# Attention logits of two heads in turns on the two row halves of TensorE, with the output projection inside a task

## The edit

Group A's heads go two to a task, and A tasks alternate with B tasks: eight tasks a block. The logits of a task's two heads (or two maps) are issued in turns, a piece of at most 512 columns on rows 0 to 63 and then one on rows 64 to 127, into different PSUM banks; for blocks 0 to 3 the two halves of one lg tensor hold a pair, and from block 4 on a pair takes both tensors whole. The indexer's heads go in such pairs too, and a pair waits there until both heads of the pair before are read. Turned blocks go in groups of up to four, which may hold blocks of both heads, through a ring of four group buffers instead of two buffers of a whole head, and the values of a group are made two groups later. The output projection and the router of the block before are issued ahead of the last group of a task, with their turns ahead of that task's groups.

```diff
...
-        pT = [at(12288 + 1024 * i, NT, P) for i in range(2)]
+        pT = [at(12288 + 512 * i, 4, P) for i in range(RING)]
...
-        TASKS = [(t, k) for t in range(NT) for k in range(AH + BH)]
+        TASKS = [(t, k % 2, k // 2) for t in range(NT) for k in range(2 * BH)]
         NTK = len(TASKS)
-
-        l_uses = []
-        n_free = {"act": 0, "dve": 0, "exp": 0}
-
-        def use_l(who):
-            n_free[who] += 1
-            l_uses.append((who, n_free[who]))
-
-        for t in range(2, NT):
-            for h in range(8):
-                use_l("act")
-        FINISH_AT = {3: "mix", 8: "rows"}
+        LAST_A, LAST_B = 2 * BH - 2, 2 * BH - 1
+
+        def pieces(i):
+
+            t, b, _ = TASKS[i]
+            return [(j, c) for j in range(1 if b else 2) for c in range(t + 1)]
+
+        GROUPS_T = [(i, g) for i in range(NTK) for g in range((len(pieces(i)) + 3) // 4)]
+        gid_of = {ig: n for n, ig in enumerate(GROUPS_T)}
+
+        def n_groups(i):
+            return (len(pieces(i)) + 3) // 4
+
+        def after_values(i):
+
+            return gid_of[i, n_groups(i) - 1] + 1
+
+        def task(t, k):
+            return t * 2 * BH + k
+
+        MIX_AT, ROWS_AT = 5, 7
         order = []
-        for i, (t, k) in enumerate(TASKS):
-            order.append(("task", i))
-            if t > 0 and k in FINISH_AT:
-                order.append((FINISH_AT[k], t - 1))
-
-        order += [("task", NTK), ("task", NTK + 1), ("turn", 0), ("shared", 0), ("mix", NT - 1), ("shared", 1)]
-        order += [("rows", NT - 1)] + [("shared", b) for b in range(2, SHB)]
-        logits_at = {}
+        for i, (t, b, c) in enumerate(TASKS):
+            k = 2 * c + b
+            order.append(("logits", i))
+            if t and k == MIX_AT:
+                order.append(("mix", t - 1))
+            if t and k == ROWS_AT:
+                order.append(("rows", t - 1))
+            for g in range(n_groups(i - 1) if i else 0):
+                if g == n_groups(i - 1) - 1:
+                    if t and k == MIX_AT:
+                        order.append(("out", t - 1))
+                    if t and k == ROWS_AT:
+                        order.append(("router", t - 1))
+                order.append(("group", gid_of[i - 1, g]))
+        order += [("group", gid_of[NTK - 1, g]) for g in range(n_groups(NTK - 1))]
+        order += [("values", len(GROUPS_T) - 2), ("values", len(GROUPS_T) - 1), ("turn", 0), ("shared", 0)]
+        order += [("mix", NT - 1), ("out", NT - 1), ("shared", 1), ("rows", NT - 1), ("router", NT - 1)]
+        order += [("shared", b) for b in range(2, SHB)]
+        N_IDX = 6 * 8
+
+        def out_bank(t):
+            return lg[1] if t == NT - 1 else lg[0]
+
+        def logit_bank(i, j):
+
+            return lg[i % 2][:, 512 * j:512 * j + 512] if TASKS[i][0] < 4 else lg[j]
+
...
+            def exponential(i, j):
+
+                t, b, c = TASKS[i]
+                n, col, q = P * (t + 1), (AH if b else 0) + 2 * c + j, prob[2 * b + j]
+                act.wait_ge(mx_rdy, 2 * i + j + 1)
+                act.activation(q[:, 0:n], (logit_bank(i, j) if b else q)[:, 0:n], ACT.Exp, bias=nmx[:, col:col + 1], scale=SCALE,
+                               accum_out=ssum[t % 2][:, col:col + 1]).then_inc(e_rdy, 1)
+
+            due = []
             for what, i in order:
-                if what == "task" and i < NTK:
-                    t, k = TASKS[i]
-                    n = P * (t + 1)
-                    for j, q in enumerate(prob_at[i]):
-                        n_max += 1
-                        act.wait_ge(mx_rdy, n_max)
-                        c = k if k < AH else AH + 2 * (k - AH) + j
-                        if k < AH:
-                            act.activation(prob[q][:, 0:n], prob[q][:, 0:n], ACT.Exp, bias=nmx[:, c:c + 1], scale=SCALE,
-                                           accum_out=ssum[t % 2][:, c:c + 1]).then_inc(e_rdy, 1)
-                        else:
-                            if j == 0 and prob_prev[i] >= 0:
-                                act.wait_ge(t_rdy, turned_at["task", prob_prev[i]])
-                            act.activation(prob[q][:, 0:n], lg[lu % 2][:, 0:n], ACT.Exp, bias=nmx[:, c:c + 1], scale=SCALE,
-                                           accum_out=ssum[t % 2][:, c:c + 1]).then_inc(e_rdy, 1)
-                        lu += 1
-                if what == "task" and 1 <= i <= NTK:
-                    t, k = TASKS[i - 1]
-                    if i - 1 >= 2:
-                        act.wait_ge(pv_done, i - 2)
-                    for b in range(banks(t)):
-                        turn_out(pT[(i - 1) % 2][:, 4 * b:min(4 * b + 4, t + 1), :])
+                if what == "logits":
+                    while due:
+                        exponential(*due.pop(0))
+                    due = [(i, 0), (i, 1)]
+                if what == "group":
+                    if i >= RING:
+                        act.wait_ge(v_done, i - RING + 1)
+                    a, g = GROUPS_T[i]
+                    turn_out(pT[i % RING][:, 0:len(pieces(a)[4 * g:4 * g + 4]), :])
+                    if due:
+                        exponential(*due.pop(0))
...
+                t, b, c = TASKS[i]
+                n, col, q = P * (t + 1), (AH if b else 0) + 2 * c + j, prob[2 * b + j]
+                act.wait_ge(mx_rdy, 2 * i + j + 1)
+                act.activation(q[:, 0:n], (logit_bank(i, j) if b else q)[:, 0:n], ACT.Exp, bias=nmx[:, col:col + 1], scale=SCALE,
+                               accum_out=ssum[t % 2][:, col:col + 1]).then_inc(e_rdy, 1)
+
+            due = []
             for what, i in order:
-                if what == "task" and i < NTK:
-                    t, k = TASKS[i]
-                    n = P * (t + 1)
-                    for j, q in enumerate(prob_at[i]):
-                        n_max += 1
-                        act.wait_ge(mx_rdy, n_max)
-                        c = k if k < AH else AH + 2 * (k - AH) + j
-                        if k < AH:
-                            act.activation(prob[q][:, 0:n], prob[q][:, 0:n], ACT.Exp, bias=nmx[:, c:c + 1], scale=SCALE,
-                                           accum_out=ssum[t % 2][:, c:c + 1]).then_inc(e_rdy, 1)
-                        else:
-                            if j == 0 and prob_prev[i] >= 0:
-                                act.wait_ge(t_rdy, turned_at["task", prob_prev[i]])
-                            act.activation(prob[q][:, 0:n], lg[lu % 2][:, 0:n], ACT.Exp, bias=nmx[:, c:c + 1], scale=SCALE,
-                                           accum_out=ssum[t % 2][:, c:c + 1]).then_inc(e_rdy, 1)
-                        lu += 1
-                if what == "task" and 1 <= i <= NTK:
-                    t, k = TASKS[i - 1]
-                    if i - 1 >= 2:
-                        act.wait_ge(pv_done, i - 2)
-                    for b in range(banks(t)):
-                        turn_out(pT[(i - 1) % 2][:, 4 * b:min(4 * b + 4, t + 1), :])
+                if what == "logits":
+                    while due:
+                        exponential(*due.pop(0))
+                    due = [(i, 0), (i, 1)]
+                if what == "group":
+                    if i >= RING:
+                        act.wait_ge(v_done, i - RING + 1)
+                    a, g = GROUPS_T[i]
+                    turn_out(pT[i % RING][:, 0:len(pieces(a)[4 * g:4 * g + 4]), :])
+                    if due:
+                        exponential(*due.pop(0))
                 if what == "mix":
                     turn_out(mixT[:, 0:4, :])
                     turn_out(mixT[:, 4:8, :])
-                    lu += 1
                 if what == "rows":
                     turn_out(mixT[:, 0:4, :])
                     turn_out(mixT[:, 4:8, :])
+                if what == "router":
                     turn_out(rl[:, i, :])
                     if i == NT - 1:
-                        act.wait_ge(t_out, turned_at["rows", i])
+                        act.wait_ge(t_out, turned_at["router", i])
                         act.activation(sig, rl, ACT.Sigmoid).then_inc(sig_rdy, 1)
                 if what == "shared":
                     silu(i)
@@ -983,27 +995,24 @@
             for g in range(2):
                 turn_rot(g, NT - 1)
 
-            lu = [0]
-
-            def next_l():
-                u = lu[0]
-                lu[0] += 1
-                if u >= 2:
-                    who, c = l_uses[u - 2]
-                    pe.wait_ge({"act": l_act, "dve": l_dve, "exp": e_rdy}[who], c)
-                return lg[u % 2]
+            freed = {"relu": l_act, "read": l_dve, "exp": e_rdy, "out": wo_read}
 
             pe.wait_ge(t_out, T_LN + 2 * NT)
             last = None
             for what, a, t in mixed:
                 if what == "index":
-                    for h in range(8):
-                        o, n = next_l(), P * (a + 1)
-                        r = slice(HD * (h % 2), HD * (h % 2) + HD)
```

(269 more changed lines are left out.)

59 lines of the change are left out of this document (23 added, 36 removed).

## What the kernel has to compute

```python
# indexer, for a block of 128 queries
rel = relu(einsum('bthd,bsd->bths', qib, k_idx))       # 8 heads of width 64
score = einsum('bth,bths->bts', wb, rel)               # then the 256 best admissible keys
# group A, 8 heads
logits = einsum('bthd,btkhd->bhtk', qb, k_sel) * attn_scale
prob = softmax(logits);  out_a = einsum('bhtk,btkhd->bthd', prob, v_sel)
# group B, 4 heads, two maps m each, q and k of width 64, v of width 128
logits = einsum('bthmd,bshmd->bhmts', qb, k) * scale   # masked by chunks of 64
prob = softmax(logits)
attn = prob[:, :, 0] - lam * prob[:, :, 1]
out_b = rms_norm(einsum('bhts,bshd->bthd', attn, v)) * subln_g * (1 - lambda_init)
# both
mix = einsum('bse,ed->bsd', concatenate([out_a, out_b], -1), w_o)
h = layer_norm(alpha * h + mix, ln1_g, ln1_b)
scores = sigmoid(h @ w_router)
```

## Where the time went without the edit

| kernel before | |
|---|---|
| timed, median of 3 | 2478.32 us (2470.39 to 2485.09) |
| profiled execution, its own time | 2469.18 us |
| span of the profile | 2467.5 us |
| busy over the span | TensorE 2277.8 us (92%), VectorE 1627.5 us (66%), ScalarE 939.8 us (38%) |
| chain of waits | TensorE 70% of the span, VectorE 19% |
| logits of the heads, columns 0 to `full` (line 1028) | 192.0 us busy on TensorE |

### Profiler output for the unedited kernel

The page is one execution under the profiler, slowest core; times in us unless marked ns, Lnnn a source line. Parts: engine busy times, 40 slices in busy tenths (PEclk is TensorE's granted clock), DMA queues, the critical chain, the costliest instruction groups (busy, mean ns, idle before and its releaser), DMA issues.

```text
span 2467.5 us, 30860 instructions
## 1 busy us (share of the span) xinstructions
PE 2277.8 (92%) x9070; PEld 1538.9 (62%) x9071; DVE 1627.5 (66%) x2598; ACT 939.8 (38%) x1457; POOL 394.9 (16%) x421
## 2 busy tenths in 40 slices
PE   7988999989999999998888999999999999995897
PEld 4534444446666666765446778888888878874343
DVE  7699999883324344332466777676756687776995
ACT  2211121212223233332114776665656576662110
POOL 0000244430000000000001111111111111112662
PEclk9988999986658899797888999999999999998899
DMA  4200000031122220231425988787877698886782
GB/s 179 86 0 34 34 35 34 0 149 61 42 86 86 86 86 1 86 116 47 161 95 209 340 322 319 264 313 278 322 251 273 246 385 297 324 322 265 262 277 97
DMA packets 92382, 423.91 MB, mean 172 GB/s; under 512 B 17424, under 2 KB 18576, under 8 KB 66832
## 3 DMA queue, kind: packets, MB, share of 16 engines
q1 hardware_dynamic: 53856, 301.24, 33.4%
q0 software_dynamic: 23472, 67.14, 8.5%
q10 hardware_dynamic: 14976, 54.53, 5.4%
HBM read 374.10 MB, written 100.66 MB: 192 GB/s over the span
## 4 chain that ended last, share of the span: by engine, by line
PE 70%; DVE 19%; DMA 4%; issue 4%; ACT 2%; POOL 1%; POOLq 0%; SPq 0%; ACTq 0%; DVEq 0%
PE logit L1190 20%; PE logit L1202 10%; PE acc L970 8%; PE logit L1028 7%; PE acc L1044 5%; DVE at L1392 5%; PE logit L1139 5%; DVE at L1391 5%; PE turn L946 4%; DVE acc L1730 4%; PE turn L1091 3%; DMA y_slots<-at 2%; PE logit L1060 2%; PE logit L1005 2%; PE logit L1031 1%
## 5 line engine op out<-in xcount | busy, mean ns | idle before, releaser
L970 PE MATMUL acc<-at,at 128*128 128x512 f32 (+1 forms) x1024 | 411.8, 558 | 0.0
L1548 DVE TENSOR_TENSOR lo_up<-raw_up,hi_up 128x1024 fp32r<-128x1024 f32 x256 | 296.5, 1221 | 95.8 <-ACT hi_up L788 95.6
L970 PEld LDWEIGHTS acc<-at,at 128*128 128x128 f32 x1024 | 184.3, 193 | 202.2 <-issue 202.0
L788 ACT ACTIVATE hi_up<-raw_up 128x1024 fp32r<-128x1024 f32 x256 | 249.9, 1048 | 52.0 <-DMA raw_up<-in_w_exp_up 25.7
L1190 PE MATMUL logit<-hi_up,xT_hi 128*128 128x512 f32 x768 | 204.0, 408 | 23.9 <-issue 23.1
L1190 PE MATMUL logit<-hi_up,xT_lo 128*128 128x512 f32 x768 | 195.4, 397 | 0.0
L1028 PE MATMUL logit<-at,at 64*128 64x512 f32 (+7 forms) x384 | 192.0, 619 | 0.7 <-ACT at L739 0.7
L1190 PE MATMUL logit<-lo_up,xT_hi 128*128 128x512 f32 x768 | 191.4, 392 | 0.0
L663 POOL COPY at<-idx_all 128x1 uint32 (+1 forms) x99 | 44.8, 453 | 832.4 <-PE turn L1091 720.3
L1391 DVE MAX8 at<-at 128x8 f32<-128x384 f32 (+5 forms) x192 | 171.9, 895 | 6.6
L1190 PEld LDWEIGHTS logit<-hi_up,xT_hi 128*128 128x128 f32 x768 | 139.2, 191 | 55.5 <-issue 29.3
(11 more groups left out here) (222 smaller groups left out, 3487.4 us busy)
## 6 DMA issues: line engine op xcount, KB each, us to landing
raw_up<-in_w_exp_gate SPq DMA_DIRECT2D x64, 1024.0 KB, 8.9
raw_up<-in_w_exp_up SPq DMA_DIRECT2D x64, 1024.0 KB, 11.1
raw_dn<-in_w_exp_down SPq DMA_DIRECT2D x64, 1024.0 KB, 7.9
y_slots<-at ACTq DMA_DIRECT2D x104, 512.0 KB
at<-in_w_in SPq DMA_DIRECT2D x7, 2048.0 KB, 7.8
at<-in_x SPq DMA_DIRECT2D x8, 512.0 KB, 8.2
h_emb<-at SPq DMA_DIRECT2D x8, 512.0 KB, 2.6
at<-in_w_o SPq DMA_DIRECT2D x1, 4096.0 KB, 12.9
```

Source lines behind the costliest of these rows:

```text
L788: act.activation(hi[:, h], raw_w[:, h], ACT.Copy).then_inc(hi_rdy, 1)
L970: m = pe.matmul(pa[u % 2][:, 0:n], hT[:, k, t * P:(t + 1) * P], w_sl[g % 2][:, k, 0:n], start=(k == 0), stop=(k == KC - 1))
L1548: dve.tensor_tensor(lo[:, h], raw_w[:, h], hi[:, h], ALU.subtract).then_inc(done, 1)
```

## Expected

The prediction took TensorE to bound the attention stage and summed 2478 - 60 - 18 - 6 - 10 + 12 + 8 = 2404 us, with a range of 2350 to 2458 us.

## On the chip

The edit saved 5.1% of the run time.

The kernel after took 2351.62 us (median of 4, 2348.05 to 2356.11), the kernel before on the same chip 2480.0 us (median of 4, 2470.39 to 2485.09). The ratio is 0.949 with a 95% interval of 0.945 to 0.952, 128 us less. The profiled spans are 2346.4 and 2467.5 us, 121 us apart.

A forecast was written before the change was run, and what follows sets the result against it.

The forecast's parts named there:

- TensorE bounds the stage: Attention stage: TensorE is busy in 570 of its 598 us, VectorE in 232, so TensorE savings move the end.
- The logits' overlap: Attention logits: pieces on different row halves overlap, a lone pair costing three passes for four; 60 us less of 192 us.
- The clock: Attention stage, mean clock 0.78: fewer stops may give back some 10 us now lost at 1.2 GHz.
- Standstills at the projection and the router: Output projection and router no longer wait at a standstill for ScalarE, 0.79 and 0.74 us each; some 18 us less.
- Block 0: First attention block: a chain of latencies that pairs share; 6 us less.
- Waits for the logit buffers: From block 4 on a pair takes both logit buffers, so TensorE waits for VectorE's or ScalarE's reads; some 12 us more.
- The indexer's pairs: Indexer stage, bound by VectorE: a pair now waits for both reads; 8 us more.
- The rival: Attention blocks: TensorE stands at each task, stage clock 0.65 eats the overlap; about 2500 us; slower by over 0.5% given 0.08.

## Looking back

### Why the prediction was right in its direction and too small in its size

The main cause: the logits of two heads, each of which contracts over 64 rows, now run at the same time on the two row halves of TensorE. With nothing changed but that both heads of a pair were put on one half, the kernel took 2431.4 us instead of 2351.6 us, and in the profiled executions the attention stage took 535.1 us instead of 449.7 us. There the overlap accounts for 85 of the 146 us that the stage lost. Length times granted clock is about what a stretch would take at 2.4 GHz, and by it 42 of the 85 us are work and 43 are a higher granted clock (0.87 instead of 0.81). The share of the clock is the upper one of what was seen: two of the four executions with both heads on one half took about 2421 us instead of about 2442 us, and in these the low clock cost only some 15 us more than in the kernel after. That kernel also ran one expert block more, which is 12 us of its time and no part of the stage.

The kernel was forecast at 2404 us, 74 us below the 2478 us known then, and came out at 2351.6 us, 128 us below the 2480.0 us measured beside it. The measured time lies 1.6 us inside the range of 2350 to 2458 us, and two of its four executions lie below the range. That the range held is luck, as nothing in it stood for a clock that gave seven times what was put down for it.

- TensorE bounds the stage: right. It was busy in 568 of 595 us before and in 411 of 450 us after.
- The logits' overlap, forecast at 60 us from a model in which two heads take three passes for four: mis-sized. The 0.92 us of an indexer pair that the model was built on holds a fixed part at its start and end beside the passes. Two heads of 768 columns took 1.56 us together and 2.84 us on the same half. The 1.28 us between are the passes of one head, and 0.28 us of the 1.56 us are left over. Less the same 0.28 us, the indexer's pair of 384 columns leaves 0.64 us, half of 1.28 us for half the columns, which is two passes and not three. The other three pairs of the same block took 1.63, 1.65 and 1.85 us, so the overlap was between the model's and a whole one. By length times clock it saved 42 us of work, less than forecast, since TensorE waits more now (38 us against 21 with both heads on one half), and up to another 43 us by the clock, which the term did not hold.
- The clock, forecast to give back 10 us through fewer standstills: the step that failed. The low clock cost 131 us of the stage before and 58 us after, 73 us less, and standstills had no part in it that shows: with the waits for ScalarE's copies put back the clock was still 0.87 and the time 10 us up. What counted was the rows that the logits fill. In the kernel before, with nothing changed but the logits made over 128 rows instead of 64, the clock of the stage rose from 0.78 to 0.92 and the stage fell from 595 to 509 us with the same columns. In the order of the kernel after, without overlap, 128 rows gave a clock of 0.93 where 64 gave 0.81. The added rows held the other head's data, so whether rows of zeros would do the same stays open. One fall to 1.2 GHz behind two waits of 0.8 us had been taken for the work of the waits; the run with the waits put back does not bear that out. The Trainium skill, "TensorE: Matmul & The Clock Gate", section "What's actually happening", has the gate set by how busy TensorE has lately been. By the time it was busy this case does not agree, as it was busy for 96% of the stage at a clock of 0.81 and for 91 to 92% at 0.87 and 0.93.
- Standstills at the projection and the router, forecast at 18 us: mis-sized, 10 us by the kernel that put them back. The waits of 0.79 and 0.74 us that the term was read from would give 21 us over seven blocks and both steps; in the kernel before, the waits directly ahead of the two steps were 10.0 us in all.
- Block 0, forecast at 6 us: from the first logits of block 0 to those of block 1 it took 34.7 us before and 26.8 us after, 8 us.
- Waits for the logit buffers, forecast at 12 us of loss: about right. The next logits waited five times, 9.2 us in all, for VectorE to read the output projection, and 0.9 us for other reads:

```profile
PE logit L1038 <- DVE at L1670: 9.2, 5, 2.9
```

- The indexer's pairs, forecast at 8 us of loss: up to 9 us by the first attention logits, 541.4 us with single heads and 550.2 us in pairs. The totals, 2345.8 and 2351.6 us, are not set apart by their intervals.
- Not foreseen: between the last logits and the last output projection the kernel after lost 12.6 us. TensorE waited 13.6 us for the shared expert's rows instead of 4.8 us. Their load follows that of the shared expert's weights, which SyncE issues behind the store of block 6's normed rows. The output projection now stands later in a block, so this store came 2 us behind the last logits instead of 43 us ahead of them, and the weights were still under way. This is read from the trace; no run changed it.
- The rival, a clock that falls because one pair holds both buffers (about 2500 us): TensorE did stand still for longer, and the clock rose all the same.

Open: the new order of work without overlap still gained 60 us in the stage (595.4 to 535.1), 31 us of work and 29 us of clock. The standstills and block 0 are 18 us of the work; fewer and better filled turns may be part of the rest, which no run shows. Why the clock is higher there (0.81 against 0.78) was not taken apart. Each stage clock here is that of one profiled execution.

### What to carry to other kernels

In this kernel matmuls that contract over 64 rows cost twice: half the array's rows stay empty, and the granted clock of their stage was lower (0.78 with 64 rows, 0.92 with 128). Issue two of them next to each other on different row halves and into different PSUM banks; taking turns within long ones is not needed. Where no partner can be found, look at the granted clock first, and consider making the operand 128 rows deep with zeros in the rest. That was not tried here, as the runs filled the rows with another head's data. With such rows the work did not grow beyond what the clock's two digits leave open (469 us against 464 us).

### What the runs showed of the hardware that was not expected

- Rows in use and the granted clock: with equal columns, order and waits within each pair of kernels, logits over 64 rows came with stage clocks of 0.78 and 0.81, and over 128 rows, filled with another head's data, with 0.92 and 0.93.
- The same kernel with both heads of a pair on one row half ran at a granted clock of 0.920 and 0.922 in two executions and of 0.932 in two, over 20 us apart.
- Two heads' logits overlapped as much as in turns even where all columns of the first were issued ahead of those of the second. The timeline of TensorE in that kernel has, for two maps of block 5 of 704 columns each:

```profile
869.64 1.46 PE L1037 MATMUL logit<-at,at 64*128 64x512 f32 x8
870.93 0.34 PE L1043 MATMUL logit<-at,at 64*128 64x64 f32 x4
```

Eight records in 1.46 us, where one such map took 1.29 us before. The Trainium skill, "TensorE: Matmul & The Clock Gate", section "The mechanism", lets matmuls of different row groups run at the same time but start in the order of the program. That they run at the same time, the trace agrees with; started strictly in program order, the second map could not have begun before the first one's last piece, and by an estimate from the 1.29 us of one map the two would have taken over 2 us instead of 1.46 us.
